# A hybrid decoder layer on eight cores: norms beside the preceding block, w2 in two loads, the gate's later passes one unit behind

### What is the reference?

```python
x = x + 0.5 * swiglu(rms_norm(x), w1, w3, w2)          # FFN 1, 2816 wide
P = rms_norm(x) @ w_in                                 # 3584 columns: q k v (attention), q f i g (recurrence)
A = dilated_attention(qk_norm_rope(q), qk_norm_rope(k), v)   # 8 heads, 3 patterns of windows
R = hgrn2(q, f, i) ; R = rms_norm(R) * silu(g)         # 4 heads, state 128x128
x = x + concat(A, R) @ w_out
x = x + 0.5 * swiglu(rms_norm(x), w1b, w3b, w2b)       # FFN 2
swiglu(h, w1, w3, w2) = (silu(h @ w1) * (h @ w3)) @ w2
```

### Which lines change?

The weights of `merge` are set anew. A block's norm is spread over the `v` units of the block ahead of it, and only the first block's norm stands in front. The sums of squares get a third buffer and are loaded up to 20 places ahead instead of 14. Each w2 chunk is loaded in two DMAs of 11 of the 22 slices, one behind and for `wa`, one behind and for `wb` (also where POOL loads it and where SP copies it back). ACT's second and third pass of a gate become a unit `fl`, which the list holds one PE unit behind `fa`. The gain of q and k is kept once per kind (128 columns instead of 512) and read with a broadcast over four heads; this makes the constants 384 columns narrower.

```diff
-W_LEAD, W_NORM, W_V, W_QK, W_S2, W_S, W_P2, W_FIN, W_WO = 6.0, 2.0, 0.25, 1.0, 0.8, 0.5, 0.0, 1.5, 0.85
+W_LEAD, W_NORM, W_V, W_QK, W_S2, W_S, W_P2, W_FIN, W_WO = 4.0, 3.0, 0.5, 0.85, 0.7, 0.95, 0.0, 1.0, 0.85
-LATER = {"fb": "fd", "wb": "wq", "wo": "wq", "S": "sx", "fin": "fx"}
+LATER = {"fa": "fl", "fb": "fd", "wb": "wq", "wo": "wq", "S": "sx", "fin": "fx"}
...
-        m += [(("cw", "wv", seq), 0), (("cw", "wqk", seq, 0), 0)]
+        m.append((("cw", "wv", seq), 0))
+    m += lead(norm(("m", seq, 0)), W_NORM)
     for b in range(4):
-        m += lead(norm(("m", seq, b)), W_NORM)
-        for tt in range(4 * b, 4 * b + 4):
-            m.append((("v", seq, tt), W_V))
+        ahead = norm(("m", seq, b + 1)) if b < 3 else []
+        m += [(y, 0) for y in ahead[0:1]]
+        for i in range(4):
+            m.append((("v", seq, 4 * b + i), W_V * 0.5))
+            m += [(y, 0) for y in ahead[1 + 2 * i:3 + 2 * i]]
+            m.append((("gap",), W_V * 0.5))
+        if b == 0 and seq == 0:
+            m.append((("cw", "wqk", 0, 0), 0))
...
-                    m.append((("S", seq, q, 4 + t), W_S))
+                    m.append((("S", seq, q, 4 + t), 0 if t % 4 == 1 and t > 1 else W_S))
...
-        m.append((("vt", seq, tt), W_V))
+        m.append((("vt", seq, tt), W_V * 0.25))
...
-    for kind, halves, depth in (("w13", ("fa", "fb"), 4), ("w2", ("wa", "wb"), 2)):
+    for kind, halves, depth in (("w13", ("fa", "fb"), 4), ("w2", ("wa",), 2), ("w2", ("wb",), 2)):
...
-        at = max(i - 14, sst[key] + 1, nbs[n - 2][0] if n >= 2 else 0)
+        at = max(i - 20, sst[key] + 1, nbs[n - 3][0] if n >= 3 else 0)
...
                     act(ee, psf[b], AF.Exp, mark("silu", (x[1:], 1)), scale=-1.0)
+                elif k == "fl":
+                    x = x[1:]
+                    ee = E[fseq[x[1:]] % 2][:, :]
                     w.wait_ge(*at("silu", (x[1:], 1)))
                     act(ee, ee, AF.Ln, mark("silu", (x[1:], 2)), bias=1.0, scale=1.0)
...
-                    gq = cf[:, GQK:GQK + 512].rearrange("p (h d) -> p h d", d=64)
+                    gq = cf[:, GQK:GQK + 128].rearrange("p (a d) -> p a d", d=64).unsqueeze(2).to_broadcast([128, 2, 4, 64])
...
-                    e.tensor_tensor(out=q3[:, :, 0:16], in0=q3[:, :, 0:16], in1=gq[:, :, 0:16], op=ALU.mult).then_inc(*mark("qg", x[1:]))
-                    e.tensor_tensor(out=r3[:, :, 16:64], in0=q3[:, :, 16:64], in1=gq[:, :, 16:64], op=ALU.mult)
+                    e.tensor_tensor(out=q4[:, :, :, 0:16], in0=q4[:, :, :, 0:16], in1=gq[:, :, :, 0:16], op=ALU.mult).then_inc(*mark("qg", x[1:]))
+                    e.tensor_tensor(out=r4[:, :, :, 16:64], in0=q4[:, :, :, 16:64], in1=gq[:, :, :, 16:64], op=ALU.mult)
...
                 elif k == "Lw2" and x[2] > 0:
-                    _, n, ph, d = x
-                    w.wait_ge(*at("pe", last2[n - 2]))
+                    _, n, ph, d, i = x
+                    w.wait_ge(*at("pe", last2[(n - 2, i)]))
...
-                    e.dma_start(out=w2s[n % 2][:, :, :], in_=w2h_d[ph // 2][d].rearrange("p (c m) -> p c m", m=128)).then_inc(
-                        *mark("w2_%d" % (n % 2), n, 16))
+                    e.dma_start(out=half(w2s[n % 2], i), in_=half(w2h_d[ph // 2][d].rearrange("p (c m) -> p c m", m=128), i)).then_inc(
+                        *mark("w2_%d%d" % (n % 2, i), n, 16))
```

More of the change, by code:

```diff
@@ L254, in schedule @@
             i, x = first[n]
-            put(last[n - depth] if n >= depth else -1, ("L" + kind, n, x[1], x[2]))
+            part = halves.index(x[0]) if kind == "w13" else int(x[0] == "wb")
+            put(last[n - depth] if n >= depth else -1, ("L" + kind, n, x[1], x[2], part))
             if x[1] == 0:
-                put(i + 1, ("B" + kind, n, x[2]))
+                put(i + 1, ("B" + kind, n, x[2], part))
     uses = [(i, x) for i, x in enumerate(u) if x[0] in ("wb", "wo")]
@@ L377, in program @@
         accb = [sb("accb%d" % i, [128, 512], BF16) for i in range(2)]
-        accr = [sb("accr%d" % i, [128, 512], BF16) for i in range(2)]
+        accr = [sb("accr%d" % i, [128, 512], BF16) for i in range(3)]
         RS = [sb("rs%d" % i, [128, 512], F32) for i in range(2)]
@@ L648, in program @@
                 last13[x[4]] = x
-            elif x[0] == "wb":
-                last2[x[4]] = x
+            elif x[0] in ("wa", "wb"):
+                last2[(x[4], int(x[0] == "wb"))] = x
         last_w2_of_0 = [x for x in sched if x[0] == "wb" and x[1] == 0][-1]
         l2of = {(x[1], x[2], x[3]): x for x in sched if x[0] == "wb"}
+        half = lambda a, i: a[:, 11 * i:11 * i + 11, :]
         wbkey = lambda ph, d, blk: l2of[(ph, d, blk)]
@@ L1208, in pool_program @@
                 elif k == "Lw2" and x[2] == 0:
[L1209 removed]
+                    _, n, ph, d, i = x
                     if n >= 2:
[L1211 to L1213 removed]
+                        w.wait_ge(*at("pe", last2[(n - 2, i)]))
+                        w.wait_ge(*at("sb2_%d%d" % (n % 2, i), n - 2))
+                    e.dma_start(out=half(w2s[n % 2], i), in_=half(w2_d[0][d].rearrange("p (c m) -> p c m", m=128), i)).then_inc(
+                        *mark("w2p_%d%d" % (n % 2, i), n, 16))
                 elif k == "cv":
@@ L1356, in sp_program @@
                 elif k == "Bw2":
-                    _, n, d = x
-                    w.wait_ge(*at("w2p_%d" % (n % 2), n))
-                    e.dma_start(out=w2h_d[0][d].rearrange("p (c m) -> p c m", m=128), in_=w2s[n % 2][:, :, :]).then_inc(*mark("sb2_%d" % (n % 2), n, 16))
+                    _, n, d, i = x
+                    w.wait_ge(*at("w2p_%d%d" % (n % 2, i), n))
+                    e.dma_start(out=half(w2h_d[0][d].rearrange("p (c m) -> p c m", m=128), i), in_=half(w2s[n % 2], i)).then_inc(
+                        *mark("sb2_%d%d" % (n % 2, i), n, 16))
                 elif k == "Lr":
@@ L1471, in make_consts @@
     kn = np.asarray(inputs["k_norm"], f32).reshape(64)
-    cf[:, GQK:GQK + 512] = np.concatenate([np.tile(qn, 4), np.tile(kn, 4)])[None, :]
+    cf[:, GQK:GQK + 128] = np.concatenate([qn, kn])[None, :]
     lbl = np.asarray(inputs["hg_lb_logits"], f32).reshape(2, 4, 128)
```

34 lines of the change are left out of this document (17 added, 17 removed).

### What did one profiled run look like?

The page is one execution under the profiler, slowest core; times in us unless marked ns, Lnnn a source line. Parts: engine busy times, 40 slices in busy tenths (PEclk is TensorE's granted clock), DMA queues, the critical chain, the costliest instruction groups (busy, mean ns, idle before and its releaser), DMA issues.

```text
span 3094.5 us, 46575 instructions; the slowest of 8 cores (3078.7 to 3094.5 us)
## 1 busy us (share of the span) xinstructions
PE 2734.1 (88%) x14892; PEld 1271.2 (41%) x14892; DVE 1230.7 (40%) x1967; ACT 1330.9 (43%) x2196; POOL 588.8 (19%) x952
## 2 busy tenths in 40 slices
PE   5999998798888898898857889889989898999999
PEld 2444443344434444343323345345444343444444
DVE  3434313254454336453233534442555532544311
ACT  4555422344445356363222444453664531555500
POOL 0000043060060113332210501400332321000000
PEclk9999999899999999998888999999999999999999
DMA  7333499637645735746765245235235377311034
GB/s 190 82 76 72 111 244 270 192 102 183 155 96 157 186 85 138 183 128 173 251 219 166 93 123 162 93 106 169 88 108 167 110 250 234 123 35 42 18 131 133
DMA packets 201517, 436.74 MB, mean 141 GB/s; under 512 B 51168, under 2 KB 76896, under 8 KB 199136
## 3 DMA queue, kind: packets, MB, share of 16 engines
q1 hardware_dynamic: 192992, 380.29, 38.7%
q0 software_dynamic: 8288, 53.48, 11.1%
HBM read 402.24 MB, written 102.24 MB: 163 GB/s over the span
## 4 chain that ended last, share of the span: by engine, by line
PE 65%; DMA 11%; ACT 9%; issue 6%; DVE 4%; SPq 3%; POOL 2%; ACTq 0%; DVEq 0%; POOLq 0%
PE psf L692 22%; PE psf L701 12%; DMA x<-xr 5%; PE pso L692 5%; PE psS L692 5%; ACT fe L853 4%; ACT region L853 4%; PE pso L782 3%; PE pso L701 2%; PE psS L701 2%; PE psS L742 2%; PE psS L782 2%; DMA w2s<-w2ah 2%; PE pso L756 1%; DVE region L1069 1%
## 5 line engine op out<-in xcount | busy, mean ns | idle before, releaser
L692 PE MATMUL psf<-region,w13s 128*128 128x512 bf16 x4232 | 1016.5, 392 | 37.9 <-DVE region L1069 29.0
L692 PEld LDWEIGHTS psf<-region,w13s 128*128 128x128 bf16 x4232 | 413.2, 100 | 542.6 <-issue 105.4
L701 PE MATMUL psf<-region,w2s 128*128 128x512 bf16 x2112 | 497.5, 391 | 54.1 <-DMA w2s<-w2ah 24.1
L853 ACT ACTIVATE fe<-fe 128x512 f32<-128x512 f32 x704 | 443.1, 629 | 66.1 <-ACT fe L853 1.8
L853 ACT ACTIVATE region<-psS 128x1024 bf16<-128x1024 f32 (+3 forms) x267 | 218.1, 817 | 319.8 <-PE psS L742 187.3
L701 PEld LDWEIGHTS psf<-region,w2s 128*128 128x128 bf16 x2112 | 206.0, 100 | 315.4 <-issue 94.2
L853 ACT ACTIVATE fe<-psf 128x512 f32<-128x512 f32 x265 | 157.5, 594 | 364.2 <-PE psf L692 364.0
L1034 DVE TENSOR_TENSOR fu<-psf,fe 128x512 f32<-128x512 f32 x265 | 181.6, 685 | 211.2 <-ACT fe L853 210.6
L1038 DVE TENSOR_TENSOR region<-psf,fu 128x512 bf16<-128x512 f32 x264 | 182.6, 692 | 86.6 <-PE psf L692 61.4
L1194 POOL TENSOR_TENSOR acc<-acc,sq 128x512 f32<-128x512 f32 x96 | 112.8, 1175 | 512.4 <-ACT sq L853 511.7
L1045 DVE SCALAR_TENSOR_TENSOR xr<-psf,xr 128x512 f32<-128x512 f32 x96 | 66.3, 691 | 326.9 <-PE psf L701 290.1
(11 more groups left out here) (128 smaller groups left out, 2736.0 us busy)
## 6 DMA issues: line engine op xcount, KB each, us to landing
w13s<-w13bh SPq DMA_DIRECT2D x110, 512.0 KB, 3.6
xr<-x SPq DMA_DIRECT2D x192, 256.0 KB, 5.2
w13s<-w13ah SPq DMA_DIRECT2D x88, 512.0 KB, 4.6
xh<-x SPq DMA_DIRECT2D x160, 256.0 KB, 5.1
x<-xr SPq DMA_DIRECT2D x128, 256.0 KB, 5.9
w2s<-w2bh SPq DMA_DIRECT2D x40, 704.0 KB, 5.2
w2s<-w2ah SPq DMA_DIRECT2D x32, 704.0 KB, 6.6
region<-vd SPq DMA_DIRECT2D x24, 768.0 KB, 8.8
```

Of the source, the lines that this page charges most:

```text
L692: ins = e.matmul(psf[b], lhsT=w13s[n % 4][:, 0 if k == "fa" else 1, kc, :], rhs=rhs, start=(kc == 0), stop=(kc == 7))
L701: ins = e.matmul(psf[b], lhsT=w2s[n % 2][:, c, :], rhs=rhs, start=(c == 0), stop=(c == NFC - 1))
L853: e.activation(out=out, in_=in_, func=func, **kw).then_inc(*done)
```

### How long did it take before?

| what | value |
|---|---|
| three runs of the kernel | 3100.69, 3106.32, 3502.55 us (median 3106.32) |
| the profiled execution's own time | 3095.85 us |
| its span on the slowest core (cores: 3078.7 to 3094.5) | 3094.5 us |
| PE busy | 2734.1 us (88%), 14892 matmuls |
| ACT, DVE, POOL busy | 1330.9, 1230.7, 588.8 us |
| mean granted clock of PE | 0.954 |
| moved by DMA | 436.74 MB, mean 141 GB/s |

### Did it help?

Run time went down by 5.8%.

| | before | after |
|---|---|---|
| three runs | 3100.69, 3106.32, 3502.55 us | 2926.39, 3019.62, 3037.1 us |
| profiled execution | 3095.85 us | 2926.39 us |
| ratio after/before, 95% interval | | 0.9417 [0.9353, 0.9481] |

In some executions the cores of one die run at a lower clock (0.93 instead of 0.97 in two of the three runs after); the ratios leave these out, so the median of the runs after, 3019.62, is not the number to compare. By the ratio the change saves 0.0583 x 3100 = 181 us.

What follows compares the result with a forecast made beforehand. PE was taken to bound the kernel, with 360 us idle and a low clock around it. Terms 48 - 10 + 35 + 18 + 24 + 20 = 135 us gave 2961, forecast as 2968 us; range 2905 to 3050.

Steps and rivals of the forecast that it cites:

- Late passes: Gate's Ln and Exp placed one unit behind `fa`: 34 waits of `ff` and `rt` shrink; gain 24 us, bounds 0 and 35.
- Scores' weights: Score groups: a half behind nearly each score unit cuts waits for ACT from 69.6 to 22 us; gain 48, bounds 0 and 62.
- Halves taken from `qk`: `qk` stretches lose 2.7 halves each; cost 10 us over 64 tiles, bounds 0 and 19.
- POOL is next: In `qk`, PE's need per tile falls to 3.4 us, then POOL with its signalling, at 3.4 to 3.6, is late next.
- Norms: Norm and `v` stretches of both sequences: shorter `v` and `nb` waits; gain 35 us, bounds 8 and 55.
- w2: w2 in two loads, 352 KB landing in 5.4 us: shorter waits for w2; gain 18 us, bounds -27 and 37.
- Clock: Half of PE's long gaps gone, so less time at the low clock; gain 20 us, bounds 0 and 43.
- all waits named go: Rival: norms, scores and gate reach their upper bounds; 180 us gained, 2923 us; chance 0.09.
- the rings: Rival: norms and w2 wait for x tiles instead; norms give 8, w2 nothing; 3023 us; chance 0.16.
- ACT did not set the scores' pace: Rival claimed ACT sets the scores' pace: no gain there, little clock; 75 us gained, 3028 us; chance 0.10.
- POOL's price: POOL's products with the broadcast gain: 1450 ns per tile taken; rival at upper end, 2560 ns: +71, 3039 us, chance 0.08.
- the banks were not starved: Rival claimed late passes starve the banks, each gate stalling PE in mixed stretches: +264, 3232 us; chance 0.05.

### Why was the prediction right, and where it missed?

**Late passes, the step that was mis-sized.** The term was 24 us, bounded by 35; it measured 85 us undone from the kernel after and 73 us alone. The step counted only the 34 waits of `ff` and `rt` in the earlier trace rows. These went as told (35.5 to 9.3, and back to 31.5 with both passes at `fa`), worth 33 to 37 us with the clock. But the same order on ACT stands in the scores (19 to 28 us) and in `qk` (27 us beside the new weights), and no part of the term looked there. The earlier trace rows had the case in view: ACT's Ln and Exp of 1.35 us ahead of a score's exp were read as a reason for the weights alone. Undone or alone, the measured gain lies beyond the term's upper bound of 35; that the total still fell into the range is luck as far as this term goes.

**Scores' weights.** 48 us forecast, 42 (undone) to 57 (alone) measured in the scores' lost time of core 7, 44 and 47 as means of the eight cores. The score waits came to 16.0 against a forecast of 22, but the weights without the late passes leave 28.0 to 29.9, so the waits got below 22 by the other edit. The sums are one short: the weights add up to 239.4 and 235.4, and one half stands alone at the end of the first mixed stretch, five at the end of the second.

**Halves taken from `qk`.** 10 us forecast, 12 measured with the late passes. The two of sequence 0 are 68.7 and 67.1 us long where 68 to 70 were told, and POOL's two products with the broadcast gain take the 1450 ns of the earlier trace rows:

```profile
L1277 POOL TENSOR_TENSOR region<-region,cf_sb 128x384 bf16<-128x384 f32 x64 | 63.9, 999 | 0.0
...
L1276 POOL TENSOR_TENSOR region<-region,cf_sb 128x128 f32<-128x128 f32 x64 | 29.0, 453 | 305.0 <-DVE region L1101 297.0 <-PE pso L741 5.9 <-PE psf L700 1.8
```

The reason given, that POOL is next, missed: alone the weights cost 35 us, over the bound of 19, with POOL's two products at 998 and 453 ns, and with ACT's passes moved it is 12; so the late one was ACT, as the two timelines and the kernel with the passes back beside `qk` show. Nor did POOL come next once the passes were moved: `qd`'s wait for it is 8.2 us with the new weights and 8.6 with the old, while that for DVE's copy is 17.3 with the new and 12.4 with the old.

**Norms.** 35 us forecast, 22 found in the norm stretches. In sequence 1 the waits of `v` and `nb` fell from 46.0 to 23.1, against a forecast of 24; beside them `fa`'s wait for the normed tiles grew from 4.6 to 8.0, which no term had. In sequence 0 the `v` waits went, and the wv wait, which was told to stay at 13 us, went too; but `nb` of block 1, which now stands ahead of the first `v`, waits 16.9 to 25.3 us, where I had 3 for the sums. The step that failed is that being loaded ahead of the x tiles is enough: the load does stand ahead of the next 13 x tiles, but SP gets to it only behind block 3's store, and it then takes 20.1 to 22.0 us to land where it took 10.4 to 12.9 before.

**w2.** 18 us forecast, 16 measured, not clear of the noise. Landing after (`w2ah` is FFN 1's w2, `w2bh` FFN 2's):

```profile
w2s<-w2bh SPq DMA_DIRECT2D x80, 352.0 KB, 4.3
w2s<-w2ah SPq DMA_DIRECT2D x64, 352.0 KB, 6.0
```

The estimate was 5.4 us for both, from the 6.6 us of `w2ah` alone; the 704 KB of `w2bh` took 5.2 us before, so the two kinds differed then already. SP issues 80 DMAs more, not 72, as the eight copies back to DRAM are split too. Waits for w2 are 21.0 instead of under 20, and not all in `wo`: 14.8 there, 6.2 elsewhere.

The Trainium skill (DMA: Bandwidth & Descriptors, section Measured) asks for DMAs of 1 MiB or more. With the fixed cost of about 2.0 us in its section Anatomy of one DMA, the split would be 16 x 2 = 32 us dearer in the `wo` stretches, an estimate; both figures stand there for DMAs that GpSimd issues, and SP issues these. The runs show no such price: the kernel with whole loads was not the faster one (0.947 against 0.9417), and its waits for w2 were the longer ones.

**Clock.** 20 us forecast. Time at the low level is 2 x (1 - 0.954) x 3094.5 = 285 us before and 2 x (1 - 0.968) x 2924.8 = 187 after; by the forecast's own reckoning (half of it work, half of that lost) the 98 us are worth 24. No run isolates it.

**The sum.** 135 us forecast against 169 on the profiled executions. What it lacked is about 50 in the late passes, with some 13 given back by the norms. The undone parts add up to 85 + 41 + 53 + 16 = 195 against 181, but the 53 is not the norms' alone, so this does not tell how much of the gain the parts share. Alone in the kernel before, the passes are worth 73 and the weights 15. Of the rivals, "all waits named go" ended nearest in time, 2923, but not by its mechanism, since 29.5 + 23.1 us of the norms' waits remain. Of "the rings", the norms' half came in part (22, between its 8 and the forecast's 35) and the w2 half did not; ACT did not set the scores' pace, though 28 to 30 us of their waits stay without the late passes; POOL's price stood, and the banks were not starved (`fa`'s wait for `fu` is 7.0, before 8.2).

### What carries over to other kernels?

When one engine's program holds a chain of passes that nobody needs soon, look for everything queued behind it on that engine, in every stretch: a move of 1.3 us of work behind the next unit was worth 73 to 85 us here, because three different readers stood behind it: the scores' exp, the `qk` tiles and the recurrence. Judge edits in pairs: weights worth 15 us alone were worth 41 beside the passes, because the stretch that they shortened was limited by the queue that the other edit opened. And delay no more than the nearest consumer allows: one unit gained 85 us, and two gave some 29 of them back (25 by the mean span), in part where `wa` stands directly behind the gate that it reads. And when a unit is moved ahead in the list, look at when its input is issued and lands: with `nb` of block 1 behind four `v` a landing of 22 us cost 0.3 to 2.0 us of waiting, ahead of them 16.9 to 25.3.

### What was not expected of the hardware?

A load of 128 KB took 21.6 us from issue to landing beside x tiles, wv and wqk, against a median of 5.3 us for the 20 of its kind and at most 11.0 on the profiled core of the kernel before; without wqk beside it, it took 14.0 to 15.4. In the same stretch SP spent 21.55 us on 13 issues of x tiles, where one issue took 0.38 in the earlier trace rows. Loads of 352 KB of the two FFNs' w2 land in 6.0 and 4.3 us (medians), unlike each other at the same size, as at 704 KB before (6.6 and 5.2).
